# A fused encoder layer: the convolution state turned on TensorE and stored as rows, in place of sixteen stores of single elements

### Which function is being tuned?

```
h = rmsnorm(x, g_pre);  z = h @ w_in                     # (b, t, 2048) -> all projections at once
q, k, v, ga, qi, ki, wi, bg, cg, hc, gb = split(z)
attn = attention of q over the keys that the indexer (qi, ki, wi) selects     # 8 heads of 128
u = cg * hc                                              # (b, t, 1024)
u_pad = concatenate([prev, u], axis=1)                   # prev: 2 earlier rows (zeros for the prompt)
conv = bg * (w_conv[0] * u_pad[:, 0:t] + w_conv[1] * u_pad[:, 1:t+1] + w_conv[2] * u_pad[:, 2:t+2])
conv_state = u_pad[:, -2:]                               # an output: the last two rows of u
y = x + rmsnorm(concatenate([attn * silu(ga), conv * silu(gb)]) @ w_out, g_post)
```

### Which lines change?

The eight blocks of `cs` are transposed on TensorE once the last of them is there, into the PSUM pair that the last `hc` tile has left. TensorE does this in tile 118 after its second slot, and VectorE copies the result at its third slot to a new tile `cst` [18 rows, 1024]. The release of the PSUM pair moves from `conv_input` to this copy, for the last `hc` tile alone. At slot 992 SyncE waits for the copy and stores `cst` with two transfers of 2 and 16 rows of 4 KB. The wait at the program's end counts two transfers in place of sixteen.

```diff
     return next(n for n, t in enumerate(TILES) if t[:3] == (group, kind, index))
 
 
+LAST_HC = ("B", "hc", 7)
+
 EV = {}
 EV_SPILLS = {}
 TURN = {}
...
         wcv = sb("wcv", [P, 3, 8])
         st = sb("st", [P, 8, 2 * NB])
         cs = sb("cs", [P, 8, 2 + 2 * NB])
+        cst = sb("cst", [P, 8, P])
         u_prev = sb("u_prev", [P, 8, 2])
         top8 = sb("top8", [P, 8])
         o_ssq = sb("o_ssq", [P, 5, PAIRS])
...
                     sp.wait_ge(sem_x_rdy, 9)
                     sp.dma_start(gbc[:], g_post[0:1, :].broadcast_to([P, D])).then_inc(sem_g_ld, 16)
                 if slot == SLOTS * (OUT_A + 2):
-                    sp.wait_ge(sem_hc_rdy, 16)
-                    for c in range(8):
-                        part = slice(P * c, P * c + P)
-                        sp.dma_start(conv_p[0, 0][:, part].rearrange("j p -> p j"), cs[:, c, 0:2],
-                                     allow_slow_non_contiguous=True).then_inc(sem_cs_out, 16)
-                        sp.dma_start(conv_s[0][:, :, part].rearrange("b j p -> p (b j)"), cs[:, c, 2:2 + 2 * NB],
-                                     allow_slow_non_contiguous=True).then_inc(sem_cs_out, 16)
+                    sp.wait_ge(sem_cs_cp, 1)
+                    rows = cst[:].rearrange("p c d -> p (c d)")
+                    sp.dma_start(conv_p[0, 0], rows[0:2]).then_inc(sem_cs_out, 16)
+                    sp.dma_start(conv_s[0].rearrange("b j d -> (b j) d"), rows[2:2 + 2 * NB]).then_inc(sem_cs_out, 16)
                 if slot == SLOTS * (NT - 1):
                     for i in range(5, 9):
                         load_final(i)
             for step in SIDE[TAIL]:
                 stores(step)
 
-            sp.wait_ge(sem_cs_out, 16 * 16)
+            sp.wait_ge(sem_cs_out, 32)
             sp.wait_ge(sem_fin_out, 32 * 9)
             sp.wait_ge(sem_og_out, 16 * PAIRS)
             sp.wait_ge(sem_nat_out[0], 16 * turned_before(OUT_B))
...
                 for i in range(TT[TILES[n][0]]):
                     last = transpose(ps[:, a + i // 4, P * (i % 4):P * (i % 4) + P], ev[:, e % 2, P * i:P * i + P])
                 last.then_inc(sem_nat_pe, 1)
+
+            def turn_states(n):
+
+                a = 2 * (n % 2)
+                pe.wait_ge(sem_hc_rdy, 16)
+                for c in range(8):
+                    last = transpose(ps[0:2 + 2 * NB, a + c // 4, P * (c % 4):P * (c % 4) + P], cs[:, c])
+                last.then_inc(sem_cs_pe, 1)
 
             def score_product(b, bank, operands):
                 k, c = pieces(b)
...
                     norm_unit(13 + 2 * s)
                 if n and s == 1 and TILES[n - 1][1] in TURNED:
                     turn(n - 1)
+                if n and s == 1 and TILES[n - 1][:3] == LAST_HC:
+                    turn_states(n - 1)
                 if n == NP - 1 and s % 2:
                     for i in range(4):
                         norm_unit(NX_A + 2 * (s - 1) + i)
...
                     link(nc.vector.tensor_tensor(c_up[:, 2:514], ps[:, a, 0:512], c_cg[:, 0:512], ALU.mult))
                     nc.vector.tensor_copy(cs[:, c, 0:2], c_up[:, 512:514]).then_inc(sem_hc_rdy, 1)
                 dve.wait_ge(sem_hc_rdy, m + 1)
+                if TILES[n][:3] != LAST_HC:
+                    dve.sem_inc(sem_evac[n % 2], 1)
+
+            def states_out(n):
+
+                a = 2 * (n % 2)
+                dve.wait_ge(sem_cs_pe, 1)
+                nc.vector.tensor_copy(cst[0:2 + 2 * NB].rearrange("p (a c) d -> p a (c d)", a=2),
+                                      ps[0:2 + 2 * NB, a:a + 2, :]).then_inc(sem_cs_cp, 1)
+                dve.wait_ge(sem_cs_cp, 1)
                 dve.sem_inc(sem_evac[n % 2], 1)
 
             def conv_taps(n):
...
                     conv_gate(n - 1)
                 if n and s == 2 and TILES[n - 1][1] in TURNED:
                     turned_out(n - 1)
+                if n and s == 2 and TILES[n - 1][:3] == LAST_HC:
+                    states_out(n - 1)
                 if n and s == 0 and TILES[n - 1][1] == "o" and TILES[n - 1][2] % 2:
                     product_out(n - 1)
                 if n == NP - 1 and s % 2:
```

More of the change, by code:

```diff
@@ L350, in build @@
          sem_cg_rdy, sem_hc_rdy,
-         sem_gb_silu, sem_gb_used, sem_const, sem_wcv_ld, sem_st_ld, sem_g_ld) = semaphores(
+         sem_gb_silu, sem_gb_used, sem_const, sem_wcv_ld, sem_st_ld, sem_g_ld, sem_cs_pe, sem_cs_cp) = semaphores(
             "w_hi w_lo gemm passed nat_pe nat_cp nat_sq o_cp og_out "
-            "cg_rdy hc_rdy gb_silu gb_used const wcv_ld st_ld g_ld")
+            "cg_rdy hc_rdy gb_silu gb_used const wcv_ld st_ld g_ld cs_pe cs_cp")
         (sem_x_ssq, sem_x_ms, sem_x_rt, sem_x_rs, sem_x_sc, sem_x_rdy, sem_x_half, sem_x_read, sem_x_tr, sem_x_hi,
```

### What did one profiled run look like?

The page is one execution under the profiler, slowest core; times in us unless marked ns, Lnnn a source line. Parts: engine busy times, 40 slices in busy tenths (PEclk is TensorE's granted clock), DMA queues, the critical chain, the costliest instruction groups (busy, mean ns, idle before and its releaser), DMA issues.

```text
span 2441.9 us, 33635 instructions
## 1 busy us (share of the span) xinstructions
PE 2265.5 (93%) x13997; PEld 2084.0 (85%) x13997; DVE 993.1 (41%) x1702; ACT 718.5 (29%) x1089; POOL 758.6 (31%) x328
## 2 busy tenths in 40 slices
PE   5999999999999999999999999999999409999997
PEld 5999998999999999777778888878778409999997
DVE  4000008862431112553138697978855104313212
ACT  5121222311111144443333424242345103323221
POOL 4333332232233332322223343434322002223442
PEclk9999999999999999999999999999999759999998
DMA  6333333252222353546553443344344993235644
GB/s 162 107 105 91 105 100 80 73 111 61 72 80 75 94 163 96 162 132 159 160 142 106 109 108 94 99 106 112 90 120 146 18 49 98 78 96 194 251 164 164
DMA packets 441895, 276.86 MB, mean 113 GB/s; under 512 B 74064, under 2 KB 420496, under 8 KB 439696
## 3 DMA queue, kind: packets, MB, share of 16 engines
q1 hardware_dynamic: 441744, 274.71, 45.4%
HBM read 230.58 MB, written 44.09 MB: 112 GB/s over the span
## 4 chain that ended last, share of the span: by engine, by line
PE 78%; DVE 9%; issue 6%; DMA 2%; ACT 2%; SPq 2%; another core or an unknown queue 0%; DVEq 0%; ACTq 0%
PE ps L891 54%; PE ps L921 15%; PE ps L940 3%; PE ps L848 2%; PE ps L991 2%; DVE isc L1522 1%; DVE top L1521 1%; PE ps L1063 1%; DVE act_lo L1345 1%; DVE isc L1509 1%; SPq L785 1%; DVE F L1560 1%; DMA w_raw<-in_w_in 1%; PE ps L974 1%; DVE F L1584 1%
## 5 line engine op out<-in xcount | busy, mean ns | idle before, releaser
L820 POOL TENSOR_TENSOR w_lo<-w_raw,w_hi 128x1024 fp32r<-128x1024 f32 x308 | 744.1, 2416 | 1630.6 <-ACT w_hi L1092 1630.5
L891 PE MATMUL ps<-act_hi,w_hi 128*128 128x320 f32 (+1 forms) x2928 | 838.4, 340 | 7.1 <-DVE act_lo L1345 4.1
L891 PE MATMUL ps<-act_lo,w_hi 128*128 128x320 f32 (+1 forms) x2928 | 830.3, 337 | 0.0
L891 PE MATMUL ps<-act_hi,w_lo 128*128 128x320 f32 (+1 forms) x2928 | 830.1, 337 | 0.0
L1092 ACT ACTIVATE w_hi<-w_raw 128x1024 fp32r<-128x1024 f32 x308 | 326.1, 1059 | 846.2 <-PE ps L891 532.9
L891 PEld LDWEIGHTS ps<-act_hi,w_hi 128*128 128x128 f32 x2928 | 511.6, 188 | 54.4 <-issue 14.4
L891 PEld LDWEIGHTS ps<-act_hi,w_lo 128*128 128x128 f32 x2928 | 512.3, 188 | 39.4
L891 PEld LDWEIGHTS ps<-act_lo,w_hi 128*128 128x128 f32 x2928 | 512.2, 188 | 35.5
L921 PE MATMUL ps<-w_hi,act_hi 128*128 128x256 f32 x1152 | 327.5, 284 | 2.3 <-ACTq L1159 1.1
L921 PE MATMUL ps<-w_hi,act_lo 128*128 128x256 f32 x1152 | 326.7, 284 | 2.2 <-issue 2.2
L921 PE MATMUL ps<-w_lo,act_hi 128*128 128x256 f32 x1152 | 326.6, 284 | 0.9 <-issue 0.9
(11 more groups left out here) (147 smaller groups left out, 1499.2 us busy)
## 6 DMA issues: line engine op xcount, KB each, us to landing
w_raw<-in_w_in SPq DMA_DIRECT2D x244, 512.0 KB, 4.1
w_raw<-in_w_out SPq DMA_DIRECT2D x64, 512.0 KB, 4.5
qraw<-z_qi SPq DMA_DIRECT2D x24, 256.0 KB, 4.8
fin_x<-in_x_prompt SPq DMA_DIRECT2D x6, 1024.0 KB, 8.3
conv<-z_mix SPq DMA_DIRECT2D x16, 320.0 KB, 3.8
z_og<-ev SPq DMA_DIRECT2D x8, 640.0 KB, 4.7
fin_o<-z_og SPq DMA_DIRECT2D x5, 1024.0 KB, 5.7
out<-fin_o SPq DMA_DIRECT2D x10, 512.0 KB, 5.1
```

Source lines behind the costliest of these rows:

```text
L820: nc.gpsimd.tensor_tensor(w_lo[:, r], w_raw[:, r], w_hi[:, r].bitcast(F32), ALU.subtract).then_inc(sem_w_lo, 1)
L891: last = nc.tensor.matmul(ps[:, bank + x, 0:w], wt[:, r, k % 8], a[:, k, w * x:w * (x + 1)], start=(k == 0 and wt is w_hi and a is act_hi) ...
```

### How fast was the old version?

| | |
|---|---|
| median of 2 runs | 2442.44 us |
| lowest and highest | 2439.89 and 2444.98 us |
| the profiled execution, its own time | 2443.65 us |
| its span | 2441.9 us |
| TensorE matmul busy (share of the span) | 2265.5 us (93%) |
| VectorE busy | 993.1 us (41%) |
| ScalarE busy | 718.5 us (29%) |
| GpSimd busy | 758.6 us (31%) |
| mean granted clock of TensorE | 0.973 |
| packets moved by DMA | 441,895, of which 74,064 under 512 bytes |

### What happened to the run time?

The edit saved 4.2% of the run time.

The changed kernel takes 2347.88 us (median of 11 runs, 2341.93 to 2350.58), the kernel before 2447.79 us (median of 10, 2439.89 to 2468.65). The ratio is 0.9582, with a 95% interval of 0.9559 to 0.9604: faster by 4.2%. The forecast was 2348 us in a range of 2343 to 2356.

What follows compares the result with a forecast made beforehand. TensorE bounds the kernel except from 1925 to 2013 us, where weight loads stand behind sixteen scattered `cs` stores. Removed 88.2 + 6.1 + 1.6 = 95.9, added 1.1: 2443.65 to 2348.9, for a median 2348 us, range 2343 to 2356.

Steps and rivals of the forecast that it cites:

- The long wait: TensorE's wait ahead of the value product of tile 125, from 1925.28 to 2013.47 us; claimed to go entirely, 88.2 us.
- The hole: Stretch from 1925 to 2013 us in which TensorE worked 0.28 us of 88, the weight loads standing behind the `cs` stores.
- The slow approach: Tile 125 from 1911.15 us up to TensorE's 88.19 us wait: 14.1 us against 8.0 undisturbed; 6.1 us claimed as removed.
- The restart: First value matmuls and next 15 matmuls after TensorE's 88.19 us wait, slow at a lower clock; 1.6 us claimed as removed.
- The added 1.1 us: TensorE in tile 118: about 0.2 us waiting for the last `cs` copy plus 0.9 us for eight transposes.
- The copy on VectorE at nothing: Copy out of PSUM after tile 118's second score step, 1.4 us at most, claimed covered by VectorE's 1.45 us idle time.
- The later release of the PSUM pair: Tile 117's pair, released near 1782.5 us; next used by tile 119 at 1788.45, 6 us of slack, nothing added.
- The sum: For the profiled execution: 2443.65 - 95.9 removed + 1.1 added = 2348.9 us; 1.2 less for a median.
- The small wait: Rival at tile 125's first value product: TensorE waits 3.3 us, with an uncovered, stretched copy 2354 us; chance 0.13.
- The held queue: Rival: the row stores hold SyncE's queue as the sixteen stores did, transposes come on top, 2443.5 us; chance 0.04.
- The low clock: Rival: TensorE's clock falls at the `cs` wait in tile 118, about 1776 us, and stays low, 2918 us; chance 0.01.
- the slack of the weight ring: Experiments' theory: three weight buffers filled ahead hide short load delays; stores spread out, 5 to 10 us each, would be covered.

### Why was the prediction right?

*The long wait, 88.2 us, goes entirely:* shown. The first value product of tile 125 has no wait, and the kernel without stores has none either, so no second cause stood behind the first. The hole is not the same in every run: with the same sixteen stores it was 94.5 us in another profile. That profile took 6.5 us more than the one of the kernel before (2450.10 against 2443.65), about as much as its hole is longer. Whether the hole also explains why the kernel before has a median of 2447.79 over ten runs, 5.4 above the two runs that I had, is not shown. So the gain was 99.9 us where I forecast 94.4, and the ratio that I implied, 2348 / 2442.44 = 0.961, lies just above the measured interval. That the changed kernel's median came within 0.2 us of the forecast is partly luck: its runs spread over 8.7 us, and the lowest, 2341.93, lies below my range.

*The slow approach, 6.1 us, is the scatter's:* shown. The eight microseconds that I worked out for the undisturbed stretch were 8.06, from 1910.37 to 1918.43. *The restart, 1.6 us:* shown; the first pieces after the product are 0.70 and 1.78.

*The added 1.1 us:* shown in the trace. From the last `cs` copy to the first matmul of tile 119 it is 1788.45 - 1776.15 = 12.30 us before and 1787.60 - 1774.22 = 13.38 after, 1.08 more. The eight transposes and the score product behind them follow at 0.10 us each, near the 0.11 of the earlier trace rows. The Trainium skill (TensorE: Matmul & The Clock Gate, Part 4: PE-mode transpose) gives about 275 ns for one; this trace shows that as the duration of one (272 ns in the median), not as its share when several follow one another. *The copy on VectorE at nothing:* shown; 1.21 us, with 0.76 us of idle time left. *The later release of the PSUM pair:* shown to cost nothing; the copy ended at 1779.59, 8 us ahead of tile 119's first matmul, and the only wait that the trace lists for TensorE up to there is 0.4 us for the probabilities from VectorE, as before the change.

*The sum* was 95.9 - 1.1 = 94.8 us for the profiled execution; the two profiles differ by 2443.65 - 2346.64 = 97.0. Of the missing 2.2, 1.9 stood before the change does anything: the last `cs` copy came at 1776.15 before and at 1774.22 after. That is a difference between two executions, ahead of the new work.

*The rivals.* The small wait did not come. The held queue did not come with rows of 4 KB, but it is a real case: the same 18 rows in single elements lose 127 us (0.0516 x 2453). The low clock did not come: from 1774 to 2300 us the granted clock is 1.00.

*Where my reasoning was wrong,* it was in the experiments, not in the sum. I took the slack of the weight ring for a cover that can be used again with each store. What the runs show is that a scattered store blocks the loads for 24 us even alone, too long for that slack, and that parts of 512 pieces still make weights late. Two things stay open: why TensorE stops with no engine named beside spread stores, and whether a second engine's queue for the scatter would have kept the weights on time, which no run tried. The prediction did not rest on any of this, since it removed all pieces at once.

### What carries over to other kernels?

When the main engine waits and the trace names no engine, follow the wait into the queue that feeds it: the stores that block are small in bytes, and the number of pieces and the length of the next issues give them away. Turn a column-wise result on TensorE and store it in rows, even where TensorE has no idle moment for it; 1.1 us of transposes replaced some 100 us here. Spreading the scatter did not hide it in either of two ways, since loads that were needed soon stood behind each part. Make its pieces larger, or place it where no engine is held up, as the loads at this kernel's start; for stores no such place was tried.

### What I had not expected of the hardware

A lone store of 2,048 four-byte pieces held the DMA engines for 24 us, and a load of weights issued behind it came late by more than the ring could cover. Scattered loads were far cheaper to issue in a row than stores: eight of 2,048 pieces took 20.6 us, 1.3 ns a piece, against 81.6 us of issuing for the 18,432 pieces stored, 4.4 ns a piece. And while the queue was full of pieces out of 128 partitions, TensorE stopped several times with no engine to wait for, for up to 1.6 us in the kernel before and once for 11.6 us with the stores spread. These stops were gone with the pieces, and did not come with the same number of pieces out of 18 partitions.
